# One barrier per stage for giving up semaphores, and u buffers shared by delta rule and attention

**Profiler page.** The page is one execution under the profiler, slowest core; times in us unless marked ns, Lnnn a source line. Parts: engine busy times, 40 slices in busy tenths (PEclk is TensorE's granted clock), DMA queues, the critical chain, the costliest instruction groups (busy, mean ns, idle before and its releaser), DMA issues. The chain is left out here.

```text
span 1686.0 us, 47605 instructions; the slowest of 8 cores (1525.8 to 1686.0 us)
## 1 busy us (share of the span) xinstructions
PE 1407.8 (84%) x17288; PEld 855.2 (51%) x17288; DVE 820.4 (49%) x1521; ACT 871.0 (52%) x1562; POOL 653.2 (39%) x970
## 2 busy tenths in 40 slices
PE   0588888888889888899999864688888499999998
PEld 0245555555555555555555543234444286676663
DVE  1438676767676776766566897123335200000000
ACT  2456666676766666667656653355454252342220
POOL 2434334433443344434434332686431162343230
PEclk9899999999999999999999885799998699999999
DMA  7634232223321232323110020566558501112101
GB/s 199 233 101 127 77 89 81 73 65 89 91 82 59 89 89 77 98 93 98 31 65 3 27 77 26 188 188 179 184 185 277 211 28 48 41 63 76 40 24 63
DMA packets 56980, 165.92 MB, mean 98 GB/s; under 512 B 6048, under 2 KB 6304, under 8 KB 55712
## 3 DMA queue, kind: packets, MB, share of 16 engines
q1 hardware_dynamic: 56736, 162.70, 30.6%
HBM read 145.90 MB, written 16.78 MB: 96 GB/s over the span
## 5 line engine op out<-in xcount | busy, mean ns | idle before, releaser
L569 PE MATMUL ps<-uT,WW 128*128 128x512 bf16 x1120 | 283.2, 383 | 15.9 <-ACT WW L684 15.9
L1807 POOL TENSOR_TENSOR aT<-rz 128x256 bf16<-128x256 f32 x192 | 117.6, 614 | 198.9 <-ACT rz L1753 198.6
L569 PEld LDWEIGHTS ps<-uT,WW 128*128 128x128 bf16 x1120 | 104.6, 98 | 133.1 <-issue 24.1
L583 PE MATMUL ps<-prw,dgw 128*128 128x512 bf16 x560 | 149.5, 390 | 13.4 <-ACT prw L723 12.0
L732 ACT ACTIVATE thb<-ps 128x512 f32<-128x512 f32 x152 | 90.7, 597 | 135.2 <-PE ps L583 134.7
L623 ACT ACTIVATE ABt<-ps 128x1024 bf16<-128x1024 f32 x128 | 130.8, 1022 | 50.2 <-PE ps L379 33.3
L1753 ACT ACTIVATE rz<-ps 128x256 f32<-128x256 f32 x192 | 73.4, 384 | 118.3 <-PE ps L1694 114.9
L1694 PE MATMUL ps<-nT,W1a 128*128 128x256 bf16 x1152 | 129.1, 275 | 1.3 <-ACT nT L1741 1.3
L1694 PEld LDWEIGHTS ps<-nT,W1a 128*128 128x128 bf16 x1152 | 113.7, 99 | 16.6 <-issue 1.7
L766 DVE TENSOR_TENSOR XY<-ps,XY 128x512 bf16<-128x512 f32 x160 | 109.5, 684 | 18.6 <-PE ps L407 17.7
L1098 POOL COPY prw<-prw 128x3 bf16<-128x3 bf16 x140 | 27.4, 196 | 231.9 <-PE ps L583 231.6
(11 more groups left out here) (258 smaller groups left out, 3505.0 us busy)
## 6 DMA issues: line engine op xcount, KB each, us to landing
xTq<-xsT SPq DMA_DIRECT2D x62, 512.0 KB, 3.9
stgA<-w_ff SPq DMA_DIRECT2D x58, 512.0 KB, 5.5
xtok<-xs SPq DMA_DIRECT2D x56, 512.0 KB, 3.8
cqT<-w_in SPq DMA_DIRECT2D x15, 512.0 KB, 5.6
xTq<-w_in SPq DMA_DIRECT2D x12, 512.0 KB, 3.9
xres<-xs SPq DMA_DIRECT2D x12, 512.0 KB, 6.2
out<-xres SPq DMA_DIRECT2D x12, 512.0 KB, 5.6
hn<-out SPq DMA_DIRECT2D x12, 512.0 KB, 4.9
```

Of the source, the lines that this page charges most:

```text
L569: m = e.matmul(bank[:, 0:512], lhsT=Wc(kt, c0, c0 + 128), rhs=U[:, kt, :], start=(kt == 0), stop=(kt == 7))
L583: m = e.matmul(ps[q % 2][:, 0:512], lhsT=dgw[:, p, j, :], rhs=prw[:, p, j:j + 512], start=(j == 0), stop=(j == 3))
L1807: e.tensor_tensor(out=aT[ob % 2][:, ft, :], in0=rz[z % 2][:], in1=rz[z % 2][:], op=ALU.mult).then_inc(s_aT, 1)
```

**Old kernel.**

| | before |
|---|---|
| median of 3 runs | 1684.42 us |
| lowest | 1684.33 us |
| profiled execution's own time | 1687.75 us |
| its span (core 7, the slowest) | 1686.0 us |
| spans of cores 0 to 3 | 1525.8, 1658.0, 1666.8, 1680.1 us |
| spans of cores 4 to 7 | 1530.7, 1650.3, 1671.7, 1686.0 us |
| mean granted TensorE clock, core 7 | 0.948 |
| TensorE busy | 1407.8 us (84%) |
| VectorE, ScalarE, GpSimd busy | 820.4, 871.0, 653.2 us |

**Reference program.**

```python
u = rms_norm(h, mix_norm_gain)
proj = u @ w_in                       # attention q,k,v | delta q,k,v | gate | decay, beta
aq, ak, av, dqkv, dgate, da, db = jnp.split(proj, SPLITS, axis=-1)
o_att = chunked_rel_attention(aq, ak, av, ...)     # own chunk of 64 and 8 before it
o_att = rms_norm(o_att, att_out_gain)
dqkv = causal_short_conv(dqkv, dn_conv_w)
o_dn = gated_delta_rule(dq, dk, dv, log_decay, beta)   # chunked recurrence
o_dn = rms_norm(o_dn, dn_out_gain) * silu(dgate)
h = h + jnp.concatenate([o_att, o_dn], axis=-1) @ w_out
z = rms_norm(h, ffn_norm_gain) @ w_ff1
h = h + jnp.square(relu(z)) @ w_ff2
```

**Patch.** The callbacks are registered once for each stack, and all semaphores of the stack are gathered in one list. The two u buffers are allocated ahead of the delta rule, and both stages use them. `sp_deep` loads the attention's first two superblocks of u in the drain, at step `16 * NSB + 2`, after waits for the last projection, for the last read of u by `columns`, and for all stores to `u_keep`; the block's end waits for the loads. `s_ul` then counts from the third superblock on.

```diff
+    owned = {}
         def sems(stack, names):
             got = [nc.alloc_semaphore(name=f"s_{n}_{len(made)}") for n in names.split()]
             if stack is not root:
-                stack.callback(nc.all_engine_barrier)
-                stack.callback(nc.clear_and_free_semaphores, got)
+                if id(stack) not in owned:
+                    owned[id(stack)] = []
+                    stack.callback(nc.all_engine_barrier)
+                    stack.callback(nc.clear_and_free_semaphores, owned[id(stack)])
+                    stack.callback(owned.pop, id(stack))
+                owned[id(stack)].extend(got)
             return got
...
             catdn = SB(s12, "catdn", [128, nown * TT, 512], BF16)
+            uA = [SB(s12, f"uA{i}", [128, 8, 512], BF16) for i in range(2)]
...
-                uT = [SB(s1, f"uT{i}", [128, 8, 512], BF16) for i in range(2)]
+                uT = uA
...
+                s_ua = sems(s1, "ua")[0]
...
+                            if a == 16 * NSB + 2:
+                                e.wait_ge(s_pj, len(ITEMS))
+                                e.wait_ge(s_pco, NSB)
+                                e.wait_ge(s_us, 16 * (NSB - SPRE + 1))
+                                for j in range(2):
+                                    e.dma_start(out=uA[j][:], in_=u_keep[j]).then_inc(s_ua, 16)
                             if a in WEIGHT and WEIGHT[a] + 2 < 12:
                                 e.wait_ge(s_ac, WEIGHT[a] + 1)
                                 load_weight(WEIGHT[a] + 2)
-                    e.wait_ge(s_us, 16 * (NSB - SPRE + 1))
+                    e.wait_ge(s_ua, 32)
...
-            uA = [SB(s13, f"uA{i}", [128, 8, 512], BF16) for i in range(2)]
...
-                        if p == 0 and kind == ("k" if j < 2 else "q"):
-                            e.wait_ge(s_ul[j % 2], 16 * (j // 2 + 1))
+                        if p == 0 and kind == "q" and j >= 2:
+                            e.wait_ge(s_ul[j % 2], 16 * (j // 2))
...
-                    load_u(0)
-                    load_u(1)
                     for w in range(3):
                         load_weight(w)
```

**Predicted.** The prediction took TensorE to bound most of the span, and a seam without compute to bound it where the change acts. It summed 5.0 + 2.4 + 1.6 + 7.6 = 16.6 us, 1684.4 to about 1668 us, range 1661 to 1676.

**Outcome.** The edit saved 0.7% of the run time.

| | before | with the change |
|---|---|---|
| median | 1684.51 us | 1673.77 us |
| lowest | 1682.25 us | 1668.55 us |
| profiled execution's own time | 1687.75 us | 1673.26 us |
| its span (slowest core) | 1686.0 us (core 7) | 1671.7 us (core 3) |
| spans of cores 3 and 7 in it | 1680.1, 1686.0 us | 1671.7, 1667.1 us |

The ratio is 0.993, with a 95% interval of 0.9912 to 0.9947: 11.8 us less by the ratio, 10.7 by the medians. The forecast was 16.6 us less, 1668 us, with a range of 1661 to 1676. In some executions of most kernels one die or both ran at a lower granted clock, and the kernel with the change then took 1753 us or more; ratios and means here are of the other executions.

The account below looks back on a forecast made before the run.

Parts of the forecast that it names:

- two kinds of empty time between stages: Between delta rule and attention: semaphore barriers, one per call, and the u load's own time, together filling 14 us without compute.
- Fourteen barriers fewer: At the end of the delta rule: one of fifteen calls' barriers stays, so 5.0 us of SyncE's waits go.
- The two later groups: Barriers ending the attention (eight waits, 2.8 us) and feed-forward part (five, 2.0 us): 2.4 and 1.6 us go.
- the first two loads of u: Attention's opening loads, moved into the delta rule's drain: 7.6 us of load time hidden, no price in the drain.
- the rival of 1693 us: Attention's opening twenty projections all at the lower clock rate: 25 us come back, about 1693 us; no separate chance given.
- the last one, 1684.4 - 16.6 = 1667.8: Whole kernel: savings of 5.0, 2.4, 1.6 and 7.6 us all taken off the time, about 1668 us, 1.0% faster.
- a gain given back in the attention: In the attention, where GpSimd and weight transfers are busy too, some gain may be lost; reason for the range 1661 to 1676.

**Why the prediction was right, and where its sum was too large.**

The main cause of the measured gain, 0.993 of the time, is what was forecast: two kinds of empty time between stages are gone. From the last store of the delta rule to the first projection of the attention the slowest cores took about 15 us and now take 2.4; the seam behind the attention fell from 6.65 to 3.5 us and the tail from 6.4 to 4.5. One barrier per stage alone made the kernel 8.8 us shorter and the u loads in the drain alone 4.2 us, together 13.0, against 11.8 for the whole change. Point by point:

- That a barrier per allocating call costs 0.36 us where nothing else runs, and that one is enough, was right. Fourteen barriers fewer were put at 5.0 us; with that part alone the time from the last store to the first load fell from 7.8 to 2.4 us, 5.4 us. The two later groups were put at 2.4 and 1.6 us and gave 3.1 and 1.9. The Trainium skill, in "Runtime: NRT & Kernel Launch", The ~15µs preamble/postamble breakdown, puts the pass of the launch's barrier through the five engines at some 355 ns. The kernel's own barriers took nearly the same in the trace, 5.0 us for 14.
- That the first two loads of u, 7.6 us in the profiled core, could be hidden in the drain was right. They are issued at 948 us, 12.6 us ahead of the drain's weight loads, the first projection waits for none, and from the first weight load to the last store the drain took 94.6 to 95.3 us after 94.4 to 95.1. The size belonged to one execution, though: with the barriers alone removed the wait for them was 5.5 us in the same core, and with the u part alone the seam was about 6 us shorter.
- That the clock would take it back, the rival of 1693 us, did not happen: the first sixteen projection matmuls took 6.20 us after and 6.31 before, and full rate came back behind them in both.
- The step that was mis-sized is the last one, 1684.4 - 16.6 = 1667.8. The seams and the tail gave 17.4 us in cores 3 and 7 against the mean of two profiles of before, more than the sum. But the sum took the length of the stages between them as fixed, and the two cores' mean spans fell by only 13.0 and 13.7 us (nine executions against 47), while those of the six other cores fell by all that their seams gave (15.8 against 15.5). The range of 1661 to 1676 held the time, but partly by luck: it allowed for a gain given back in the attention, and in two profiles of either kernel, cores 3 and 7, the attention was only 0.8 us longer and the delta rule ended 4.1 us later.
- Of this lateness in the delta rule a part is traced. The barriers left out also shorten the code of the roles ahead of the last one in the program. With only that done, and not one instruction changed in what cores 3 and 7 run, VectorE had three idle gaps of 0.43, 0.36 and 0.26 us without a releaser in the delta rule, the granted TensorE clock fell behind the second of them (0.66 in the next 5 us, 1.00 before), and core 3 took 1690.8 us instead of 1680.7: the kernel was 0.5% slower. The changed kernel has the same gaps at the same instructions, and behind the second a step 1.9 us longer. In all eight core profiles with the gaps the delta rule's last store started at 1055.4 to 1063.3 us (mean 1058.2), in the eight without them at 1051.1 to 1055.5 (mean 1053.9).
- It does not account for the time of the whole kernel. When the other roles kept their barriers, the gaps went and the delta rule ended at 1054.2 us, but cores 3 and 7 still took 1669.6 and 1668.7 us, no less than the 1668.3 and 1667.9 with the gaps. The attention was 248 to 249 us long in that profile, against 241 to 250 before. What the end lost there, and whether the change has a part in it, stays open, and so does the cause of the 4 us as a whole. That the gaps are made by the fetching of instructions is inferred from their moving with the code, and no run shows the fetch itself. The Trainium skill, in "Runtime: NRT & Kernel Launch", Instruction fetch mechanics, has each engine's code streamed in blocks of 256 instructions at a cost that is mostly hidden. Gaps that depend on the place of the code would fit that, and here 0.26 to 0.43 us were not hidden.

**What to carry to other kernels.**

Look at the seams between stages for barriers that follow the number of allocation calls, and for first loads that could be issued in the drain of the stage ahead: both are read straight off SyncE's waits and the idle time before the first matmul. Here all of it arrived in six cores and about three quarters in the two that set the time (13.0 and 13.7 of 17.4 us). When the metric is the slowest core, take the mean span of each core over several executions, since a single pair of profiles had core 7 gaining 18.9 us and core 3 only 8.4 for the same edit. Before an edit is blamed or praised for a few us, look for issue gaps in stages it did not touch: a control that moves only the code changed this kernel by 0.5%.

**What the runs showed of the hardware.**

Two cores that execute the same instructions took 10.1 us more (core 3, standard error of the mean 1.1) and 2.9 us more (core 7, standard error 3.3) when only the code of other roles, ahead of theirs in the program, became shorter. The three gaps on VectorE, 0.43, 0.36 and 0.26 us, were the same to a hundredth of a microsecond in both cores and in all four profiles that have them, of three kernels. The one of 0.36 us was followed by a fall of the granted clock (0.69 over 5 us instead of 1.00), four 128x512 matmuls in 1.68 us instead of 1.03, and a step 1.9 us longer. A barrier of all engines between stages took 0.36 us, fourteen in a row 5.0 us.
